# A decoder block with mixture of experts on one core: the last run's up-projection moved behind the down-projection of the run before

## The chip, the cores and the metric

The kernel runs on 1 core of one Trainium2 chip. The metric is the device time of one execution in microseconds (us). TensorE (PE) multiplies matrices and loads its stationary operand in instructions of its own (PEld), VectorE (DVE) and ScalarE (ACT) read the results from the accumulation banks and do the elementwise work, GpSimd (POOL) issues the gathers and scatters, SyncE (SP) issues the large transfers.

## What is computed

One decoder layer on 512 tokens of width 1024 in float32: a mixer, a cross attention, and a mixture of 32 experts of which each token takes 4, each followed by an addition to the residual `x`. The change touches only the experts and the last norm. Cut to what matters:

```python
def expert_block(args):
    xb, e = args
    u = xb @ w_up[e] + b_up[e]                      # 1024 -> 2 x 1024
    glu = jnp.minimum(u[:, :D_FF], SWIGLU_LIMIT)
    lin = jnp.clip(u[:, D_FF:], -SWIGLU_LIMIT, SWIGLU_LIMIT)
    act = glu * jax.nn.sigmoid(SWIGLU_ALPHA * glu) * (lin + 1.0)
    return act @ w_down[e] + b_down[e]              # 1024 -> 1024
...
y = y_pad.reshape(cap, D)[dest] * gate[order][:, None].astype(t.dtype)
return jax.ops.segment_sum(y, tok, num_segments=N).reshape(B, S, D)
...
x = x + moe_ffn(rms_norm(x, norm_ffn_g[l]), w_router[l], b_router[l],
                w_up[l], b_up[l], w_down[l], b_down[l])
return rms_norm(x, norm_final_g)
```

## The kernel before

**Runs.** The mixer, the cross attention and the router take the first third of the time. Then come 32 runs, one for each expert, in an order computed from the number of tokens each expert got (`order_i`). A run has 96 token slots (wide: part A of 64 and part B of 32) or 64 (narrow: part A alone). Runs 29 and 30 are wide, run 31, the last (`LAST`), is narrow. Experts with more tokens than slots would get an extra run in a loop behind the last one; in the profiled execution that loop is branched around.

**What a run does.** GpSimd gathers the rows of its tokens (`gather`, L731 to L740), TensorE transposes them (`rows_T`), ScalarE and VectorE copy them back (`rows_out_A`, `rows_out_B`). The up-projection (`up_first`, `up_pair`, L901 to L932) multiplies them with 8 chunks of weights into banks 0 to 2. SwiGLU (`swiglu`, L1850 to L1877) is on VectorE, with the sigmoid on ScalarE (`gates`). TensorE transposes the result (`hidden_T`, L874 to L885), ScalarE copies part A back (`hidden_out_A`, L1439), VectorE part B (`hidden_out_B`, L1882). The down-projection (`down`, L940 to L975) multiplies with 4 chunks into banks 3 and 4. ScalarE scales the result with the gates (`results`, L1449 and L1452), VectorE adds the two halves of part B (`results_B`, L1886 to L1897), and GpSimd adds the rows to `acc_rows` in the chip's main memory with an indirect transfer (`scatter`, L742 to L756); `acc_rows` begins as the residual. "Up-31" below is the up-projection of run 31, "down-30" the down-projection of run 30.

**Order of the engines.** Every engine has its order written out by hand, and they meet in counting semaphores. An iteration of run r on TensorE (L1195) is: first pair of chunks of up-(r+1), transposes of run r's hidden rows, the rest of up-(r+1), down-r. So SwiGLU of run r+1 runs while TensorE does down-r. On VectorE the iteration (L1942) does `results_B` of run r-1 and the selector for down-r, then the copy of run r's part B, then SwiGLU of run r+1.

**Transfers.** Each chunk is 1 MB (128 rows of 8 KB). SP issues them all on one queue in the order in which TensorE uses them (`next_chunks`, L569 to L586; L592 to L599): up-(n+1), down-n. They go around 16 slots (`moe_slot`, L311 to L319): slots 0 and 1 are `ring[4]` and `ring[5]`, 8 to 11 are `ring[0]` to `ring[3]`, the others lie in `arena`, `x_res` and `actT`, which are free by then. A chunk's issue waits until the chunk 16 places ahead of it has been used (`chunk_used`). The selectors `sel_up` and `sel_down` pick an expert's bias with a small bf16 matmul ahead of a projection.

**The end.** When the scatter of run 30 is done, GpSimd raises `all_added`, and SP reloads the sums into `x_fin` (`reload`, L601 to L604), which lies in `ring[0]` and `ring[1]`: four blocks of 128 tokens and 512 KB. Run 31 is not scattered: ScalarE puts its scaled rows into `y_last`, and TensorE spreads them over the tokens with a 0/1 matrix `pick31` (L1235), which VectorE makes (L1974, L1975). For the blocks 1 and 3 TensorE adds the reloaded sums by a multiplication with the identity (L1241), for the blocks 0 and 2 VectorE does (L2007). ScalarE then squares and sums each block (L1267), VectorE scales it (L2015) and SP stores it (L622).

```python
def iteration(r, more=True):                    # TensorE, L1195
    up_first(r + 1, r, UP_CHUNKS)
    hidden_T(r)
...
    for pair in range(1, KT // 2):
        up_pair(r + 1, r, UP_CHUNKS, pair)
...
    down(r, r, 2 * UP_CHUNKS)
```

Of the kernel before, what the change touches and what calls it, by code (L numbers as in the profile page):

```python
# [173 lines left out]
def decoder_block(nc, A, slots=SLOTS):  # L174
    T, D = A["x"].shape[1], A["x"].shape[2]
    NB, KT = T // P, D // P
# [29 lines left out]
    with ExitStack() as ctx:  # L206
# [101 lines left out]
        memT_slot = arena[:, at_kx - 2560:at_kx - 512]  # L308
        x_fin = ring_flat[:, 0:2, :].rearrange("p s n -> p (s n)").rearrange("p (b n) -> p b n", b=NB)
        x_res_w = x_res.rearrange("p b n -> p (b n)")  # L310
# [185 lines left out]
        MAIN = NE * PER_EXPERT  # L496
        EXTRA_SLOTS = (0, 1, 2, 3, 4, 5, 6, 7, 10, 11, 12, 13)

# [23 lines left out]
        def _(sp_):  # L522
# [46 lines left out]
            def next_chunks(e, up):  # L569
                for c in range(UP_CHUNKS if up else DOWN_CHUNKS):  # L570
                    n = issued[0]
                    issued[0] += 1
                    if n >= MOE_RING:
                        sp_.wait_ge(chunk_used, n - MOE_RING + 1)
                    elif n == DENSE_AT:
                        ready(sp_, group_jobs[("co", 0)])
                    elif n == DENSE_AT + 2:
                        ready(sp_, group_jobs[("co", 1)])
                    elif n == DENSE_AT + DENSE_RING:
                        ready(sp_, ("router", NB - 1))  # L580
                    elif n == DENSE_AT + DENSE_RING + 1:
                        sp_.wait_ge(rows_out, 16 * 2 * NB)
                    elif n == DENSE_AT + DENSE_RING + 2:
                        sp_.wait_ge(xgT_done, 1)
                    slot = n % MOE_RING
                    sp_.dma_start(moe_slot[slot], up_chunk(e, c) if up else down_chunk(e, c)).then_inc(chunk_in[slot], 16)  # L586
# [6 lines left out]
            for n in range(1, NE):  # L593
                later = None
                if n < LAST:
                    later = sp_.value_load(order_i[0:1, n + 1:n + 2], min_val=0, max_val=NE - 1)
                    next_chunks(later, True)
                next_chunks(e, False)
                e = later  # L599
# [198 lines left out]
        def _(pe):  # L798
# [136 lines left out]
            def hidden_ready(r):  # L935
                pe.wait_ge(hTA_ready, r.times(1, 1))
                if r.wide:
                    pe.wait_ge(hTB_ready, r.wides())
# [255 lines left out]

            def iteration(r, more=True):  # L1195
                up_first(r + 1, r, UP_CHUNKS)
                hidden_T(r)
                if more:
                    pe.wait_ge(idx_ready, r.times(1, 2))
                    index(r + 2)  # L1200
                for pair in range(1, KT // 2):
                    up_pair(r + 1, r, UP_CHUNKS, pair)
                if more:
                    hidden_ready(r)
                    rows_T(r + 2)
                down(r, r, 2 * UP_CHUNKS)

            for n in range(LAST - 1):
                iteration(Run(n))
            iteration(Run(LAST - 1), more=False)  # L1210
            pe.wait_ge(lists_ready, 2)
# [34 lines left out]
        def _(a):  # L1246
# [207 lines left out]

            def iteration(r, more=True):
                results(r + -1, r + -1, 2 * UP_CHUNKS)
                hidden_out_A(r)
                gates(r + 1)
                if more:
                    rows_out_A(r + 2)  # L1460

# [11 lines left out]
            for n in range(LOOP_TO, LAST - 1):  # L1473
                iteration(Run(n))
            iteration(Run(LAST - 1), more=False)
            results(Run(LAST - 1), Run(LAST - 1), 2 * UP_CHUNKS)
            hidden_out_A(Run(LAST))
# [22 lines left out]
        def _(v):  # L1500
# [338 lines left out]
            def select_down(col):  # L1839
                v.tensor_scalar(sel_down, ones[:, 0:WIDE], col, None, ALU.mult).then_inc(sel_down_ready, 1)  # L1840
# [100 lines left out]

            def iteration(r, more=True, first=False, table=False):  # L1942
                if not first:
                    select_up(r + 1, part_of_run(r + 1))
                if more:
                    e = v.value_load(order_i[0:1, bass.ds(r.times(1, 2), 1)], min_val=0, max_val=NE - 1)
                    slots_of((r + 2).wide, e, 0)
                if not first:
                    results_B(r + -1, r + -1, 2 * UP_CHUNKS)
                select_down(part_of_run(r))  # L1950
                hidden_out_B(r)
                if more:
                    rows_of(r + 2)
                if table:
                    overflow_table()
                swiglu(r + 1, r, UP_CHUNKS, r + 2 if more else None)

# [12 lines left out]
            for n in range(LOOP_TO, LAST - 1):  # L1970
                iteration(Run(n))
            iteration(Run(LAST - 1), more=False)
            v.wait_ge(pool_fills, 3)
            own(v.tensor_scalar(half_rows, half_rows, rowA_c, None, ALU.add))  # L1974
            v.tensor_scalar(pick31, half_rows, idxA_tab[:, LAST:LAST + 1], None, ALU.is_equal).then_inc(pick_last, 1)  # L1975
            results_B(Run(LAST - 1), Run(LAST - 1), 2 * UP_CHUNKS)
            select_down(part_of_run(Run(LAST)))
            hidden_out_B(Run(LAST))
# [67 lines left out]
```

## Time and profile before

| | |
|---|---|
| three runs, us | 1554.02, 1556.92, 1560.49 (median 1556.92) |
| profiled execution, first to last instruction, us | 1556.2 |
| mean granted TensorE clock, share of full | 0.993 |
| TensorE busy, us (share of the span) | 1487.3 (96%) |
| VectorE, ScalarE, GpSimd busy, us | 506.4, 247.4, 174.8 |
| read from and written to main memory | 454.46 and 16.91 MB, 303 GB/s over the span |

For the profiled execution the profile gives the span from its first to its last instruction, 1556.2 us, and no device time beside it; the median of the runs lies 0.7 us above that span. In the stage of the experts TensorE is busy in 9 tenths or more of every slice and the transfers run at 400 to 416 GB/s. A row of the timeline merges instructions of one kind that follow one another; its first two columns are start and length in us, "x16" is the count, and the bracket at the end says how long the engine had been idle and what ended that.

### The profile page before, as it was taken

Reading aid. Unit: us, or ns where it says so; the run is one execution under the profiler, and the core shown is the slowest. Engines: PE = TensorE matmul, PEld = TensorE weight load, DVE = VectorE, ACT = ScalarE, POOL = GpSimd, SP = SyncE. Lnnn points to the kernel's source line nnn. Section 1 sums busy time; section 2 is a strip of 40 time slices with the busy share of each in tenths; the row PEclk is TensorE's granted clock in tenths of the full one; section 3 lists DMA queues with packets and bytes.
Section 4 is the critical chain, followed back from the end, with each engine's and each line's share of the span. In section 5 each row is a group of like instructions: output and inputs, shape, how many; then the busy total and the mean of one; then the engine's idle time right before and its main releaser. Section 6 shows DMA issues by size and latency. Waiting matters only on the chain.

```text
span 1556.2 us, 27397 instructions
## 1 busy us (share of the span) xinstructions
PE 1487.3 (96%) x10824; PEld 617.8 (40%) x10824; DVE 506.4 (33%) x1340; ACT 247.4 (16%) x556; POOL 174.8 (11%) x191
## 2 busy tenths in 40 slices
PE   8999999999999999998999999999999999999997
PEld 4444466545554434322333333333333334334332
DVE  3224344341223544322332222332223322233223
ACT  3113433311222111100101000110001100011002
POOL 1000000070001001110101111011110112101110
PEclk9999999999999999999999999999999999999999
DMA  6211041043143889999999999999999999999995
GB/s 247 96 67 55 1 158 59 1 151 127 38 192 139 335 338 396 408 414 402 410 415 406 407 411 399 416 410 409 414 401 416 412 412 416 405 414 413 413 407 212
DMA packets 87350, 468.36 MB, mean 301 GB/s; under 512 B 12174, under 2 KB 12274, under 8 KB 37984
## 3 DMA queue, kind: packets, MB, share of 16 engines
q1 hardware_dynamic: 76056, 443.73, 70.2%
q0 software_dynamic: 11104, 22.93, 5.6%
q8 instruction: 88, 1.44, 0.4%
q14 instruction: 30, 0.25, 0.0%
q10 hardware_dynamic: 72, 0.02, 0.0%
HBM read 454.46 MB, written 16.91 MB: 303 GB/s over the span
## 4 chain that ended last, share of the span: by engine, by line
PE 45%; SPq 30%; DMA 19%; issue 2%; DVE 2%; ACT 1%; POOL 0%; DVEq 0%; ACTq 0%; POOLq 0%
SPq L586 30%; PE banks L848 24%; DMA ring<-in_w_down 10%; PE banks L908 6%; DMA ring<-in_w_up 4%; PE banks L963 3%; PE banks L930 2%; DMA x_res<-in_w_up 2%; DMA arena<-in_w_up 2%; PE banks L973 1%; PE banks L1133 1%; PE banks L1116 1%; PE banks L1003 1%; PE banks L1045 1%; PE banks L1069 0%
## 5 line engine op out<-in xcount | busy, mean ns | idle before, releaser
L848 PE MATMUL banks<-ring,actT 128*128 128x512 f32 x448 | 200.6, 599 | 0.6 <-DVEq L466 0.5
L908 PE MATMUL banks<-arena 128*32 128x512 f32 x1544 | 173.4, 594 | 4.7 <-DMA arena<-in_w_up 4.6
L1857 DVE TENSOR_SCALAR tokA<-banks 64x512 f32<-64x512 f32 x64 | 43.7, 683 | 381.0 <-PE banks L908 373.9
L908 PE MATMUL banks<-ring,arena 128*32 128x512 f32 x1344 | 149.2, 593 | 1.6 <-DMA ring<-in_w_up 1.6
L734 POOL DMA_INDIRECT arena<-h_rows,arena x31 | 32.9, 1062 | 821.0 <-DVE arena L1828 796.5
L848 PEld LDWEIGHTS banks<-ring,actT 128*128 128x128 f32 x448 | 83.8, 193 | 94.6 <-issue 92.5
L1432 ACT ACTIVATE tokA<-tokA 128x512 f32<-128x512 f32 x32 | 20.2, 630 | 482.8 <-DVE tokA L1857 482.8
L963 PE MATMUL banks<-ring,arena 128*32 128x512 f32 x768 | 93.7, 593 | 2.7 <-DMA ring<-in_w_down 2.4
L930 PE MATMUL banks<-ring,arena 128*32 128x512 f32 x656 | 84.3, 614 | 11.2 <-DMA ring<-in_w_up 11.2
L963 PE MATMUL banks<-arena 128*32 128x512 f32 x736 | 90.2, 593 | 2.1 <-DMA arena<-in_w_down 1.9
L908 PEld LDWEIGHTS banks<-arena 128*32 128x32 f32 x1544 | 47.8, 110 | 111.7 <-issue 100.1
L848 PE MATMUL banks<-actT,ring 128*128 128x512 f32 x192 | 83.5, 593 | 0.0
L908 PEld LDWEIGHTS banks<-ring,arena 128*32 128x32 f32 x1344 | 42.6, 110 | 97.5 <-issue 93.6
L908 PE MATMUL banks<-actT,arena 128*32 128x512 f32 x624 | 69.9, 593 | 0.0
L930 PE MATMUL banks<-arena 128*32 128x512 f32 x480 | 62.2, 601 | 7.7 <-DMA arena<-in_w_up 7.7
L908 PE MATMUL banks<-x_res,arena 128*32 128x512 f32 x520 | 60.4, 593 | 2.6 <-DMA x_res<-in_w_up 2.6
L848 PE MATMUL banks<-ring,tokA 128*128 128x512 f32 x128 | 56.6, 595 | 0.0
L746 POOL DMA_INDIRECT acc_rows<-arena x31 | 49.8, 1605 | 47.9 <-ACT arena L1449 39.1
L848 PEld LDWEIGHTS banks<-actT,ring 128*128 128x128 f32 x192 | 36.3, 190 | 45.4 <-issue 45.3
L1449 ACT ACTIVATE arena<-banks,arena 128x512 f32<-128x512 f32 x31 | 21.3, 688 | 194.9 <-PE banks L963 194.9
L963 PEld LDWEIGHTS banks<-ring,arena 128*32 128x32 f32 x768 | 31.2, 110 | 48.8 <-issue 21.8
L963 PEld LDWEIGHTS banks<-arena 128*32 128x32 f32 x736 | 30.2, 109 | 45.3 <-issue 20.2
(375 smaller groups left out, 1680.7 us busy)
## 6 DMA issues: line engine op xcount, KB each, us to landing
arena<-in_w_up SPq DMA_DIRECT2D x98, 1024.0 KB, 28.6
ring<-in_w_up SPq DMA_DIRECT2D x96, 1024.0 KB, 28.1
ring<-in_w_down SPq DMA_DIRECT2D x48, 1024.0 KB, 29.1
arena<-in_w_down SPq DMA_DIRECT2D x46, 1024.0 KB, 28.7
x_res<-in_w_up SPq DMA_DIRECT2D x32, 1024.0 KB, 29.6
actT<-in_w_up SPq DMA_DIRECT2D x30, 1024.0 KB, 28.8
actT<-in_w_down SPq DMA_DIRECT2D x18, 1024.0 KB, 30.1
x_res<-in_w_down SPq DMA_DIRECT2D x16, 1024.0 KB, 30.1
```

Of the source, the lines that this page charges most:

```text
L586: sp_.dma_start(moe_slot[slot], up_chunk(e, c) if up else down_chunk(e, c)).then_inc(chunk_in[slot], 16)
L734: g.indirect_dma_start(out=xgA[:, :], out_offset=None, in_=h_rows, in_offset=bass.IndirectOffsetOnAxis(ap=idxA_next[:, :], axis=0), bounds ...
L746: g.indirect_dma_start(out=acc_rows, in_=yA[:, :], out_offset=bass.IndirectOffsetOnAxis(ap=idxA_cur[:, :], axis=0), in_offset=None, bounds ...
L848: mm = pe.matmul(o, lhsT, rhs, start=(k == 0), stop=(k == KT - 1))
L908: mm = pe.matmul(bank[g][32 * t:32 * t + 32, :], lhsT, w[:, 512 * t:512 * t + 512], start=False, stop=(k == KT - 1))
L930: mm = pe.matmul(bank[g][32 * t:32 * t + 32, :], lhsT, moe_slot[slot_of(q, o + k)][:, 512 * t:512 * t + 512], start=False, stop=False)
L963: mm = pe.matmul(bank[3][rr:rr + 32, :], hTA[:, k % 4, g, k // 4, :], w[:, 512 * t:512 * t + 512], start=False, stop=(k == KT - 1))
L973: mm = pe.matmul(bank[4][rr:rr + 32, :], hTB[:, k % 4, k // 4, :], w[:, 512 * t:512 * t + 512], start=(k == 1), stop=(k >= KT - 2))
L1003: t = pe.transpose(ps(s + (half,))[:, P * kk:P * kk + P], rows[:, b, P * k:P * k + P], ident[:, :])
L1432: a.activation(sigA, gluA, ACT.Sigmoid, scale=ALPHA).then_inc(sigA_ready, 1)
L1449: a.activation(y_last if r.n == LAST else yA, bank[3][:, :], ACT.Copy, scale=gateA_tab[:, bass.ds(r.times(1), 1)]).then_inc(yA_ready, 1)
L1857: v.tensor_scalar(gluA[64 * g:64 * g + 64, :], bank[g][0:64, :], LIMIT, None, ALU.min).then_inc(gluA_ready, 1)
```

## The change

For the last two runs alone the order is turned around: down-30 now comes ahead of up-31. TensorE, ScalarE, VectorE and the order of the transfers on SP follow; the index arguments of the calls say how many chunks behind run 30's first chunk the wanted ones now stand. The two last runs are written out behind the loop, and `iteration` loses its flag `more`. `x_fin` takes two of the six slots of `ring` (2048 columns each, two blocks of tokens in a slot): before `ring[0]` and `ring[1]`, which are the slots 8 and 9 of the weights; now `ring[4]` and `ring[5]`, the slots 0 and 1 of the weights, which hold the first two chunks of down-30 in the new order. The slots of the extra runs change with it.

```diff
-        x_fin = ring_flat[:, 0:2, :].rearrange("p s n -> p (s n)").rearrange("p (b n) -> p b n", b=NB)
+        x_fin = ring_flat[:, DENSE_RING:RING, :].rearrange("p s n -> p (s n)").rearrange("p (b n) -> p b n", b=NB)
...
-        EXTRA_SLOTS = (0, 1, 2, 3, 4, 5, 6, 7, 10, 11, 12, 13)
+        EXTRA_SLOTS = tuple(range(2, 14))
...
                 later = None
+                if n == LAST - 1:
+                    next_chunks(e, False)
                 if n < LAST:
                     later = sp_.value_load(order_i[0:1, n + 1:n + 2], min_val=0, max_val=NE - 1)
                     next_chunks(later, True)
-                next_chunks(e, False)
+                if n != LAST - 1:
+                    next_chunks(e, False)
...
-            iteration(Run(LAST - 1), more=False)
+            rows_ready(Run(LAST))
+            hidden_T(Run(LAST - 1))
+            down(Run(LAST - 1), Run(LAST - 1), UP_CHUNKS)
+            up_first(Run(LAST), Run(LAST - 1), UP_CHUNKS + DOWN_CHUNKS)
+            for pair in range(1, KT // 2):
+                up_pair(Run(LAST), Run(LAST - 1), UP_CHUNKS + DOWN_CHUNKS, pair)
...
-            iteration(Run(LAST - 1), more=False)
-            results(Run(LAST - 1), Run(LAST - 1), 2 * UP_CHUNKS)
+            results(Run(LAST - 2), Run(LAST - 2), 2 * UP_CHUNKS)
+            hidden_out_A(Run(LAST - 1))
+            results(Run(LAST - 1), Run(LAST - 1), UP_CHUNKS)
+            gates(Run(LAST))
             hidden_out_A(Run(LAST))
...
-            iteration(Run(LAST - 1), more=False)
+            select_up(Run(LAST), part_of_run(Run(LAST)))
+            results_B(Run(LAST - 2), Run(LAST - 2), 2 * UP_CHUNKS)
+            select_down(part_of_run(Run(LAST - 1)))
+            hidden_out_B(Run(LAST - 1))
+            results_B(Run(LAST - 1), Run(LAST - 1), UP_CHUNKS)
+            select_down(part_of_run(Run(LAST)))
+            swiglu(Run(LAST), Run(LAST - 1), UP_CHUNKS + DOWN_CHUNKS, None)
             v.wait_ge(pool_fills, 3)
             own(v.tensor_scalar(half_rows, half_rows, rowA_c, None, ALU.add))
             v.tensor_scalar(pick31, half_rows, idxA_tab[:, LAST:LAST + 1], None, ALU.is_equal).then_inc(pick_last, 1)
-            results_B(Run(LAST - 1), Run(LAST - 1), 2 * UP_CHUNKS)
-            select_down(part_of_run(Run(LAST)))
             hidden_out_B(Run(LAST))
```

How the order of the instructions moves is shown at three places. A row is the line in the file (the changed file's lines are a few higher), the operation, the tile written and the tiles read, and a count.

TensorE before, from the last chunk of down-29 to the transposes of run 31. L921 and L949 are the bias of an up- and a down-projection; L930 and L908 are up-31, L880 and L884 the transposes of hidden rows, L963 and L973 down-projections:

```order
L973 MATMUL banks<-actT,arena 32x512 x4
L921 MATMUL banks<-arena 32x512 x4
L930 MATMUL banks<-ring,arena 32x512 x8
L880 MATMUL banks<-ident,tokA 128x128 x4
L884 MATMUL banks<-ident,tokA 128x64 x4
L908 MATMUL banks<-arena 32x512 x40
L908 MATMUL banks<-x_res,arena 32x512 x8
L949 MATMUL banks<-arena 32x512 x4
L963 MATMUL banks<-ring,arena 32x512 x8
L973 MATMUL banks<-ring,arena 32x512 x4
L1212 TENSOR_LOAD ovf
L880 MATMUL banks<-ident,tokA 128x128 x4
```

The same place after the change (L976, L966 are L973, L963; L883 and L887 the transposes; L924 the bias of up-31, L933 and L911 up-31):

```order
L976 MATMUL banks<-actT,arena 32x512 x4
L883 MATMUL banks<-ident,tokA 128x128 x4
L887 MATMUL banks<-ident,tokA 128x64 x4
L952 MATMUL banks<-arena 32x512 x4
L966 MATMUL banks<-ring,arena 32x512 x8
L976 MATMUL banks<-ring,arena 32x512 x4
L924 MATMUL banks<-arena 32x512 x4
L933 MATMUL banks<-arena 32x512 x8
L911 MATMUL banks<-x_res,arena 32x512 x8
L911 MATMUL banks<-ring,arena 32x512 x32
L1218 TENSOR_LOAD ovf
L883 MATMUL banks<-ident,tokA 128x128 x4
```

The transposes of run 30 and down-30 now stand between down-29 and up-31, and between up-31 and the transposes of run 31 there is no matmul left.

VectorE before, at the end of the runs, from the copy of run 30's part B (L1882) over SwiGLU of run 31 (L1857 to L1868) and pick31 (L1974, L1975) to the results of run 30 (L1890 to L1894) and the selector of down-31 (L1840):

```order
L1882 COPY arena<-banks 128x256
L1857 TENSOR_SCALAR tokA<-banks 64x512
L1868 TENSOR_TENSOR tokA<-tokA 128x2x128x2
L1974 TENSOR_SCALAR pbuf<-pbuf,small 128x512
L1975 TENSOR_SCALAR aT<-pbuf,arena 128x512
L1890 TENSOR_SCALAR arena<-arena 128x1
L1894 SCALAR_TENSOR_TENSOR arena<-banks,arena 64x512
L1840 TENSOR_SCALAR arena<-ones,kd_tok 128x64
```

And after the change, with the lines 7 to 11 higher:

```order
L1889 COPY arena<-banks 128x256
L1897 TENSOR_SCALAR arena<-arena 128x1
L1901 SCALAR_TENSOR_TENSOR arena<-banks,arena 64x512
L1847 TENSOR_SCALAR arena<-ones,kd_tok 128x64
L1864 TENSOR_SCALAR tokA<-banks 64x512
L1875 TENSOR_TENSOR tokA<-tokA 128x2x128x2
L1985 TENSOR_SCALAR pbuf<-pbuf,small 128x512
L1986 TENSOR_SCALAR aT<-pbuf,arena 128x512
```

The results of run 30 and the selector of down-31 went ahead of SwiGLU of run 31; pick31 stayed behind it.

SP after the change, its last issues: from down-29's last tile over down-30 and the read of the list to up-31, down-31 and the reload (rows that repeat are left out):

```order
L586 DMA actT<-in_w_down 128x2048
L586 DMA ring<-in_w_down 128x2048
L586 DMA arena<-in_w_down 128x2048
L598 TENSOR_LOAD order_i
L586 DMA arena<-in_w_up 128x2048
L586 DMA x_res<-in_w_up 128x2048
L586 DMA ring<-in_w_up 128x2048
L586 DMA x_res<-in_w_down 128x2048
L607 DMA ring<-acc_rows 128x1024 x4
```

Before, the read of the list (L596) and the eight chunks of up-31 stood ahead of down-30; the number of issues is the same.

## Rows read from the trace of the kernel before

**Rows 1.** Chain that ended last, 1486 to 1557 us: start, length, what held it

```profile
1487.22 32.01 DMA ring<-in_w_down
...
1529.05 0.70 ACT arena L1449
...
1532.43 5.44 DMA acc_rows<-arena
...
1538.38 6.61 DMA ring<-acc_rows
...
1551.92 1.28 DVE ring L2015
```

**Rows 2.** Timeline of TensorE, 1486 to 1557 us

```profile
1500.34 0.59 PE L921 MATMUL banks<-arena 128*32 128x512 bf16 x3
...
1504.52 0.66 PE L880 MATMUL banks<-ident,tokA 128*128 128x128 f32 x4
1505.10 0.46 PE L884 MATMUL banks<-ident,tokA 64*128 64x64 f32 x4
...
1516.80 1.92 PE L908 MATMUL banks<-x_res,arena 128*32 128x512 f32 x16 [0.56 <-DMA x_res<-in_w_up]
1518.54 0.40 PE L949 MATMUL banks<-arena 128*32 128x512 bf16 x4
...
1531.73 0.40 PE L949 MATMUL banks<-arena 128*32 128x512 bf16 x4 [1.36 <-ACT arena L1439]
...
1535.37 3.62 PE L963 MATMUL banks<-actT,arena 128*32 128x512 f32 x32
1540.58 3.70 PE L1235 MATMUL banks<-aT 64*128 64x512 f32 x16 [1.59 <-ACT aT L1449]
1545.03 1.98 PE L1241 MATMUL banks<-ring,ident 128*128 128x512 f32 x4 [0.74 <-DMA ring<-acc_rows]
1547.51 1.98 PE L1241 MATMUL banks<-ring,ident 128*128 128x512 f32 x4 [0.50 <-DMA ring<-acc_rows]
```

**Rows 3.** Timeline of TensorE's weight loads, 1534 to 1538 us

```profile
1536.95 0.27 PEld L963 LDWEIGHTS banks<-actT,arena 128*32 128x32 f32 x8 [0.58 <-DMA actT<-in_w_down]
```

**Rows 4.** Timeline of ScalarE, 1486 to 1557 us

```profile
1500.80 0.69 ACT L1452 ACTIVATE arena<-banks,arena 64x512 f32<-64x512 f32 x1
1505.21 0.60 ACT L1439 ACTIVATE arena<-banks 128x512 f32<-128x512 f32 x1 [3.72 <-PE banks L880]
```

**Rows 5.** Timeline of VectorE, 1486 to 1557 us

```profile
1501.52 0.74 DVE L1894 SCALAR_TENSOR_TENSOR arena<-banks,arena 64x512 f32<-64x512 f32 x1 [4.42 <-ACT arena L1452]
1502.19 0.45 DVE L1840 TENSOR_SCALAR arena<-ones,kd_tok 128x64 bf16<-128x64 f32 x1
1505.60 0.42 DVE L1882 COPY arena<-banks 128x256 f32<-128x256 f32 x1 [2.96 <-PE banks L884]
1518.79 0.68 DVE L1857 TENSOR_SCALAR tokA<-banks 64x512 f32<-64x512 f32 x1 [12.77 <-PE banks L908]
...
1522.80 1.11 DVE L1868 TENSOR_TENSOR tokA<-tokA 128x512 f32<-128x512 f32 x1
```

**Rows 6.** Windows: length, engines' busy us (instructions), granted clock, transfers' share and GB/s

```profile
232.05:233.30 1.25, 0.03 (x1) 0.06 (x1) 0.60 (x2) 0.67 (x2) 0.00 (x0) 1.00 1.05 398
...
235.00:238.50 3.50, 3.50 (x10) 2.77 (x9) 0.30 (x1) 0.78 (x4) 0.00 (x0) 0.51 0.00 0
238.50:242.00 3.50, 3.50 (x22) 2.50 (x21) 1.81 (x5) 0.00 (x0) 0.00 (x0) 1.00 0.00 0
...
549.80:551.75 1.95, 0.00 (x0) 0.01 (x1) 1.74 (x4) 0.59 (x1) 0.00 (x0) 1.00 0.99 416
552.50:555.90 3.40, 3.40 (x24) 0.92 (x20) 3.01 (x5) 1.19 (x2) 0.00 (x0) 0.50 0.53 224
556.00:559.40 3.40, 3.40 (x37) 0.94 (x29) 3.37 (x9) 0.00 (x0) 0.00 (x0) 1.00 0.00 0
...
1552.75:1556.00 3.25, 0.00 (x0) 0.00 (x0) 0.45 (x1) 0.00 (x0) 0.00 (x0) 0.50 0.71 290
```

More of the change, by code:

```diff
@@ L1193, in _, with iteration @@
             rows_T(Run(1))
-            def iteration(r, more=True):
+            def iteration(r):
                 up_first(r + 1, r, UP_CHUNKS)
                 hidden_T(r)
-                if more:
-                    pe.wait_ge(idx_ready, r.times(1, 2))
-                    index(r + 2)
+                pe.wait_ge(idx_ready, r.times(1, 2))
+                index(r + 2)
                 for pair in range(1, KT // 2):
                     up_pair(r + 1, r, UP_CHUNKS, pair)
-                if more:
-                    hidden_ready(r)
-                    rows_T(r + 2)
+                hidden_ready(r)
+                rows_T(r + 2)
                 down(r, r, 2 * UP_CHUNKS)
@@ L1453, in results, with iteration @@
                                  scale=gateB_tab[64:128, bass.ds(r.times(1), 1)]).then_inc(yB_odd_ready, 1)
-            def iteration(r, more=True):
+            def iteration(r):
                 results(r + -1, r + -1, 2 * UP_CHUNKS)
@@ L1458, in iteration @@
                 gates(r + 1)
-                if more:
-                    rows_out_A(r + 2)
+                rows_out_A(r + 2)
             a.sem_inc(yA_ready, 1)
@@ L1940, in overflow_table, with iteration @@
                 v.sem_inc(lists_ready, 1)
-            def iteration(r, more=True, first=False, table=False):
+            def iteration(r, first=False, table=False):
                 if not first:
                     select_up(r + 1, part_of_run(r + 1))
-                if more:
-                    e = v.value_load(order_i[0:1, bass.ds(r.times(1, 2), 1)], min_val=0, max_val=NE - 1)
-                    slots_of((r + 2).wide, e, 0)
+                e = v.value_load(order_i[0:1, bass.ds(r.times(1, 2), 1)], min_val=0, max_val=NE - 1)
+                slots_of((r + 2).wide, e, 0)
                 if not first:
@@ L1951, in iteration @@
                 hidden_out_B(r)
-                if more:
-                    rows_of(r + 2)
+                rows_of(r + 2)
                 if table:
                     overflow_table()
-                swiglu(r + 1, r, UP_CHUNKS, r + 2 if more else None)
+                swiglu(r + 1, r, UP_CHUNKS, r + 2)
             rows_out_B(Run(1))
```

## Prediction

> **What bounds the kernel now.** I read the chain that ended last first, then the timelines of TensorE, VectorE and ScalarE over the last 70 us, then the windows with the granted clock. Only runs 29 to 31 and the closing sums are touched, so only this stretch can move; the 1486 us ahead of it stay as they are.
>
> The chain [rows 1] reads backwards like this. The last scaling on VectorE starts at 1551.92; before it ScalarE squares the rows that TensorE summed at 1545.03 [rows 2]; TensorE had waited there for the reload of the sums (6.61 us on the DMA queues from 1538.38), the reload for the scatter of run 30 (5.44 us from 1532.43), the scatter for run 30's results (1529.05), and down-30 for its first weight chunk, which landed at 1519.23. So the chain goes through the weights until 1519 and through run 30's scatter and reload from 1529 to 1545.
>
> A second chain runs beside it, almost as late. Down-31 ends at 1538.99 (1535.37 + 3.62), ScalarE evicts it, and TensorE spreads its rows with pick31 from 1540.58, 3.70 us long, to 1544.28 [rows 2]. That is 0.7 us ahead of the reload. Whoever removes the reload from the end meets this chain at once. And it is close to its own floor: the weights of the last chunk are loaded into TensorE at 1536.95, after a wait for that chunk's transfer [rows 3], and one chunk's matmuls take about 1.9 us with their tail (3.62 us are two chunks), so TensorE could not end before 1538.85 whatever the order.
>
> **The stream of weights is not moved.** SP issues the same sixteen last chunks; only their contents are permuted (down-30 now ahead of up-31). Each goes to a slot that down-29 or older work frees, so no issue waits for anything that the change delays. Chunks number 9 to 16 land from 1519.23 [rows 1] to 1536.95 [rows 3], 7 steps in 17.72 us, 2.53 us a step. The last up-31 chunk, which was number 8 (TensorE waits 0.56 us for it until 1516.80 [rows 2]), becomes number 12: 1519.23 + 3 x 2.53 = 1526.8. SP's read of the order list moves behind four issues and adds nothing, since the transfers lag their issue by 28 us.
>
> **Down-30 comes early.** TensorE reaches it at 1500.34, where up-31 began [rows 2]. The transposes of run 30 (1504.52 to 1505.56 now, 1.04 us) come first: to 1501.4. In the old order 10 us of matmuls hid what follows, now nothing does: ScalarE is still busy with run 29 until 1501.49 and copies after that, 0.60 us [rows 4]; VectorE ends run 29's sum at 1502.26, makes the selector (0.45 us) and copies run 30's narrow half (0.42 us) [rows 5], until about 1503.0. So TensorE waits some 1.6 us. Down-30 then takes its old 10.5 us (1518.54 to 1529.05 [rows 1, 2]) to 1513.5, up-31's bias and first two chunks 4.2 us (1500.34 to 1504.52), five more chunks 1.72 us each, to 1526.3. The last chunk lands at 1526.8: the wait is swallowed, with 0.5 us to spare, and costs 0.
>
> **SwiGLU of run 31 loses its cover.** This is the main term. Old: behind up-31 TensorE had 10.5 us of down-30, and SwiGLU ran under it. New: nothing is left to do. From 1526.8: 1.92 us for the last chunk's matmuls [rows 2]; 5.19 us from their end (1518.72) to the end of VectorE's last product (1522.80 + 1.11 [rows 5]); 1.29 us from the start of the transposes to the end of ScalarE's copy (1504.52 [rows 2] to 1505.81 [rows 4]) and 0.1 for the semaphores; 7.26 us for bias and down-31 (1531.73 to 1538.99 [rows 2]). The sum is 1542.6 against 1538.99: **+3.6 us**. The queues moved past: VectorE's results of run 30 and its selector now stand ahead of this SwiGLU and are done by 1515, and the two operations for pick31 stand behind it, under down-31; ScalarE likewise.
>
> **The closing chain gets shorter.** Run 30's scatter now starts near 1515 and takes the 8.1 us from evicted results to done (1529.75 to 1537.87 [rows 1]); the reload is issued near 1523, behind the last weights on the same queue. Even if it landed only 6.6 us after the last chunk, at 1543.6, it would be there before its first use near 1544. Then the identity matmuls follow the pick31 matmuls without the waits of 0.74 and 0.50 us, the first pair about 1.0 us earlier (1540.58 + 3.44 instead of 1545.03, with eight matmuls issued every 0.43 us), and ScalarE's chain of squares, which ends the kernel, starts that much earlier: **-1.0 us**, between 0 (if another wait ends last there) and -1.7 (both waits and the overlap).
>
> **The clock.** TensorE would idle 5.2 us from 1528.7, then do about 1 us of transposes, wait again, and run down-31. The windows show what such a gap does: after idle stretches of 1.25 us (232.05 to 233.30) and 1.95 us (549.80 to 551.75) the granted clock was 0.51 and 0.50 through the next 3.5 and 3.4 us of work, that is 1.2 GHz in place of 2.4; and after the last matmul of the kernel it is 0.50 too [rows 6]. In the two low stretches TensorE started 10 and 24 matmuls, in the stretches of the same length right behind them, at full clock, 22 and 37, so a low stretch gives away 35 to 55% of its length, 1.2 to 1.9 us; I take half, 1.7. Behind a gap of 5.2 us I expect the clock to be low when work resumes. Bounds: 0, if it does not fall, as it does not at the 1.36 us wait before 1531.73 [rows 2]; and 3.4, if two such stretches are worked through. I take **+2.0**: one stretch, plus the transposes in front of it.
>
> The wait of 1.6 us before down-30 is of the size of those two gaps, so it can bring a low stretch as well: 1.7 us lost, less the 0.5 to spare, at most 1.2 at the end. Three waits of this size stand in these rows, two of them with a fall, one without; I take **+0.3**. The Trainium skill (TensorE: Matmul & The Clock Gate, Why this matters for your kernels) warns of long idle gaps between bursts of matmuls only; by it this term would be 0 and the sum 0.3 less. The falls after 1.25 and 1.95 us speak against that, and I go by the rows.
>
> **Sum.** +3.6 - 1.0 + 2.0 + 0.3 = +4.9 us on the profiled span of 1556.2 us, 1561.1. The median of the three runs shown, 1556.92, lies 0.7 above that span: **1561.8 us**, 0.3% slower. About 0.5% (7.8 us) is what a measurement of this kernel can tell from no change, so this counts as the same.
>
> **Rivals.**
> (a) The clock does not fall, or is back before down-31. For it: after the 1.36 us wait nothing happened. Against it: the idle time is four times as long. Then +3.6 - 1.0 = +2.6: 1559.5.
> (b) Slower, beyond 0.5%: the clock stays low from the gap to the end, because after it there are only short bursts with waits between. Down-31 then takes 7.0 us more, the transposes 0.7 more, and the closing matmuls up to the first identity pair 5.4 more, with the tail after them unchanged: 3.6 - 1.0 + 7.0 + 0.7 + 5.4 = +15.7, 1572.6. Against it: both low stretches shown ended after 3.5 us of work. It decides from the point at which low clock costs 2.9 us more than I took, that is, 5.8 us more at 1.2 GHz.
> (c) A small gain: the reload's removal is all that counts, because the last up-31 chunk lands far earlier than I interpolate. The floor of TensorE's end, 1538.85, and the shorter closing give at best -0.1 - 1.0 = -1.1: 1555.8. For this the chunk would have to land before 1523.1 with the clock staying up; nothing shows that.
> (d) The change doesn't do what it says. The order on the engines shows the moves on SP, TensorE and VectorE alike, and the counts of the semaphores follow the new order, so I give it nothing of its own.
>
> **How the numbers follow.** Forecast, +3.5 to +6.5: 0.55. (a): 0.25. (b) or a part of it that passes 7.8 us, with two low stretches worked through and the closing not shortened: 0.11. (c): 0.06. What I haven't seen, on either side: 0.03. All of the forecast, (a) and most of (c) lie within 0.5%. Faster by over 0.5% would need more than the floor allows: 0.02, for the measurement alone. Slower by over 0.5%: 0.12. Same: 0.86. The range takes in (a) and the upper bounds of the clock and closing terms (3.6 + 0 + 3.4 + 1.2 = +8.2, 1565.1); as the three runs shown lie from 2.9 below to 3.6 above their median, it is opened by 2.5 at both ends: 1557.0 to 1567.6.
>
> **What would show it.** In the changed profile: TensorE with a wait of 1.6 us before down-30 near 1501.4; no wait for weights until the last up-31 chunk, at 1526 to 1527.5; an idle stretch of about 5 us behind it that VectorE ends; granted clock 0.50 when down-31 begins; down-31 ending at 1542.6 to 1545.5 instead of 1538.99; the reload landed before the pick31 matmuls, which the identity matmuls follow with no gap; the chain that ended last through SwiGLU of run 31 and down-31 in place of scatter and reload. I am wrong if the last chunk of the weights lands at another time than 1536.95 by over a microsecond, if TensorE waits for the reload at all, or if the gap behind up-31 is much shorter than 5 us.

## The result and the profile after

The changed kernel takes 1562.31 us (median of 22 runs, 1556.9 to 1565.23), the kernel before, timed beside it, 1557.23 us (22 runs, 1553.15 to 1561.61). The ratio is 1.0034, with a 95% interval of 1.0025 to 1.0042: 3.9 to 6.5 us slower, 5.1 by the medians. 1561.8 was forecast. By the bound that the prediction set, 0.5%, this is no change; with so many runs the small loss can be told from none.

The profiled execution after has a span of 1558.0 us, only 1.8 more than before's 1556.2, since one execution reaches the changed stretch some us earlier or later than another. So both are measured from one point that the change does not touch, the **seam**: the start of the last eight matmuls of down-29, at 1499.48 before (0.86 us ahead of the bias row at 1500.34 [rows 2]) and at 1495.65 after. From the seam to the end of the span, the **tail**, it is 56.7 us before and 62.35 after: 5.6 more, all of it behind the seam.

The timeline of TensorE after, from the seam on (L883 and L887 are the transposes of hidden rows, L952 and L966 bias and chunks of a down-projection, L911 up-31, L1241 the pick31 matmuls, L1247 those with the identity):

```profile
1495.65 1.24 PE L976 MATMUL banks<-actT,arena 128*32 128x512 f32 x8
1496.82 0.66 PE L883 MATMUL banks<-ident,tokA 128*128 128x128 f32 x4
...
1499.03 0.40 PE L952 MATMUL banks<-arena 128*32 128x512 bf16 x4 [1.16 <-DVE arena L1889]
...
1521.54 1.92 PE L911 MATMUL banks<-ring,arena 128*32 128x512 f32 x16 [0.86 <-DMA ring<-in_w_up]
1523.94 1.92 PE L911 MATMUL banks<-ring,arena 128*32 128x512 f32 x16 [0.48 <-DMA ring<-in_w_up]
1531.05 1.12 PE L883 MATMUL banks<-ident,tokA 128*128 128x128 f32 x4 [5.18 <-DVE tokA L1875]
1532.85 0.62 PE L952 MATMUL banks<-arena 128*32 128x512 bf16 x4 [0.69 <-ACT arena L1445]
1533.25 3.63 PE L966 MATMUL banks<-arena 128*32 128x512 f32 x16
...
1538.60 3.60 PE L966 MATMUL banks<-actT,arena 128*32 128x512 f32 x32
1543.11 3.70 PE L1241 MATMUL banks<-aT 64*128 64x512 f32 x16 [0.92 <-ACT aT L1455]
1546.75 3.70 PE L1247 MATMUL banks<-ring,ident 128*128 128x512 f32 x8
```

Read it against [rows 2]. The wait before down-30 (1499.03) is there, 1.16 us. Up-31's last two chunks are waited for, 0.86 and 0.48 us, the last until 1523.94. Then comes the gap: 5.18 us, ended by VectorE's last product of SwiGLU. Bias and down-31 take from 1532.85 to 1542.20, 9.35 us, where they took 7.26. Behind them nothing waits for the reload: the identity matmuls follow pick31 at once.

The chain that ended last, after; its end answers to [rows 1]:

```profile
1495.05 28.85 DMA ring<-in_w_up
...
1523.94 1.97 PE banks L911 x16
...
1529.94 1.06 DVE tokA L1875
...
1531.05 1.13 PE banks L883 x4
1532.20 0.61 ACT arena L1445
...
1532.85 0.62 PE banks L952 x3
1533.47 8.79 PE banks L966 x61
1542.28 0.70 ACT aT L1455
...
1543.11 3.70 PE banks L1241 x16
1546.82 1.93 PE banks L1247 x4
...
1553.64 1.28 DVE ring L2024
```

It goes from the transfer of up-31's last chunk through SwiGLU of run 31 and down-31 to the closing sums. Scatter and reload, which made up [rows 1] from 1529 to 1545, are gone from it.

Windows of 1 us in the gap and behind it, after (columns as in [rows 6]; the granted clock is the third number from the end):

```profile
1529.00:1530.00 1.00, 0.00 (x0) 0.00 (x0) 0.75 (x2) 0.00 (x0) 0.00 (x0) 1.00 0.47 197
1530.00:1531.00 1.00, 0.00 (x0) 0.00 (x0) 1.00 (x2) 0.00 (x0) 0.00 (x0) 0.63 0.32 131
...
1533.00:1534.00 1.00, 1.00 (x8) 0.20 (x7) 0.01 (x1) 0.00 (x0) 0.00 (x0) 0.50 0.19 78
...
1536.00:1537.00 1.00, 1.00 (x12) 0.19 (x5) 0.00 (x0) 0.00 (x0) 0.00 (x0) 0.50 0.18 74
1537.00:1538.00 1.00, 1.00 (x12) 0.23 (x8) 0.00 (x0) 0.00 (x0) 0.00 (x0) 0.95 0.14 57
1538.00:1539.00 1.00, 1.00 (x12) 0.23 (x8) 0.00 (x0) 0.00 (x0) 0.00 (x0) 1.00 0.02 8
```

The clock falls to 0.50 inside the gap, at about 1530.3, and is full again from about 1537.1, in the middle of down-31.

### The profile page after: what moved, and what is told of

It reads as the page before. It is cut to its first block, busy times and chain, and to the rows that moved or that the text cites. A ratio compares the mean times of both kernels' runs of the same rounds, so it can differ in the third digit from the quotient of the medians.

```text
span 1558.0 us, 27397 instructions
## 1 busy us (share of the span) xinstructions
PE 1483.8 (95%) x10824; PEld 619.7 (40%) x10824; DVE 505.9 (32%) x1340; ACT 247.6 (16%) x556; POOL 175.0 (11%) x191
## 4 chain that ended last, share of the span: by engine, by line
PE 48%; SPq 26%; DMA 20%; DVE 2%; issue 2%; ACT 1%; POOL 0%; DVEq 0%; ACTq 0%; POOLq 0%
SPq L586 26%; PE banks L851 24%; PE banks L911 9%; DMA ring<-in_w_up 7%; DMA ring<-in_w_down 6%; DMA arena<-in_w_up 4%; PE banks L966 3%; PE banks L933 3%; DMA x_res<-in_w_up 2%; PE banks L976 1%; PE banks L1136 1%; PE banks L1119 1%; PE banks L1006 1%; PE banks L1048 1%; PE banks L883 1%
## 5 line engine op out<-in xcount | busy, mean ns | idle before, releaser
L911 PE MATMUL banks<-arena 128*32 128x512 f32 x1480 | 166.1, 594 | 3.7 <-DMA arena<-in_w_up 3.7
L911 PE MATMUL banks<-ring,arena 128*32 128x512 f32 x1408 | 157.4, 594 | 2.0 <-DMA ring<-in_w_up 2.0
L966 PE MATMUL banks<-arena 128*32 128x512 f32 x768 | 96.3, 603 | 2.7 <-DMA arena<-in_w_down 2.6
L966 PE MATMUL banks<-ring,arena 128*32 128x512 f32 x736 | 90.6, 593 | 2.1 <-DMA ring<-in_w_down 2.0
L911 PEld LDWEIGHTS banks<-arena 128*32 128x32 f32 x1480 | 46.3, 110 | 105.5 <-issue 94.9
L933 PE MATMUL banks<-ring,arena 128*32 128x512 f32 x624 | 77.2, 594 | 11.0 <-DMA ring<-in_w_up 11.0
L911 PEld LDWEIGHTS banks<-ring,arena 128*32 128x32 f32 x1408 | 44.9, 110 | 103.4 <-issue 96.1
L933 PE MATMUL banks<-arena 128*32 128x512 f32 x512 | 65.7, 594 | 7.3 <-DMA arena<-in_w_up 7.2
L911 PE MATMUL banks<-actT,arena 128*32 128x512 f32 x624 | 70.6, 597 | 2.0 <-DMA actT<-in_w_up 2.0
L911 PE MATMUL banks<-x_res,arena 128*32 128x512 f32 x520 | 60.6, 592 | 3.3 <-DMA x_res<-in_w_up 3.3
L966 PEld LDWEIGHTS banks<-arena 128*32 128x32 f32 x768 | 32.2, 111 | 48.9 <-issue 20.1
L966 PEld LDWEIGHTS banks<-ring,arena 128*32 128x32 f32 x736 | 31.3, 110 | 44.9 <-issue 18.5
```

The lines of the kernel that those rows point to most:

```text
L911: mm = pe.matmul(bank[g][32 * t:32 * t + 32, :], lhsT, w[:, 512 * t:512 * t + 512], start=False, stop=(k == KT - 1))
L933: mm = pe.matmul(bank[g][32 * t:32 * t + 32, :], lhsT, moe_slot[slot_of(q, o + k)][:, 512 * t:512 * t + 512], start=False, stop=False)
L966: mm = pe.matmul(bank[3][rr:rr + 32, :], hTA[:, k % 4, g, k // 4, :], w[:, 512 * t:512 * t + 512], start=False, stop=(k == KT - 1))
```

## Experiments

The theory to be tested: the loss is SwiGLU's 5.2 us without cover and the low clock behind that gap; the closing gives back a part. The rivals: the slots of the sums, the branch around the extra runs or the transfers set the end, and the clock only shows beside it. Every run was timed in five rounds against the kernel before. The table gives what the profiled executions show: the start of up-31's last chunk behind the seam, the transposes of run 31 with ScalarE's copy, bias and down-31, from the end of down-31 to the end of the span (the closing), and the tail. Each row is one profiled execution; the changed kernel, profiled twice, differs from itself by 1.2 us in the tail.

| us | last up-31 chunk | transposes, copy | bias, down-31 | closing | tail |
|---|---|---|---|---|---|
| before | - | - | 7.26 | 17.2 | 56.7 |
| changed | 28.3 | 1.80 | 9.35 | 15.8 | 62.35 |
| changed, again | 27.9 | 1.81 | 8.24 | 16.1 | 61.1 |
| 11 fillers | 28.0 | 1.29 | 7.27 | 15.9 | 63.9 |
| 5 fillers | 27.7 | 1.35 | 7.27 | 16.1 | 59.5 |
| 4 fillers, short SwiGLU | 28.7 | 1.28 | 7.27 | 16.0 | 58.7 |
| scatter held back | 26.5 | 1.81 | 9.44 | 18.3 | 63.2 |
| 5 fillers, no scatter | 27.0 | 1.34 | 7.27 | 15.8 | 58.5 |
| no scatter | 27.4 | 1.81 | 9.65 | 16.3 | 62.2 |
| old order: slots alone | - | - | 7.27 | 17.1 | 56.9 |
| old order: no scatter | - | - | 7.26 | 16.5 | 55.8 |
| old order: no branch either | - | - | 7.26 | 15.7 | 55.8 |

**Filling the gap, too full.** Eleven matmuls with the identity into a bank that nobody reads, behind up-31 on TensorE:

```diff
             for pair in range(1, KT // 2):
                 up_pair(Run(LAST), Run(LAST - 1), UP_CHUNKS + DOWN_CHUNKS, pair)
+            for _ in range(11):
+                pe.matmul(bank[7][:, :], ident[:, :], xgA[:, :], start=True, stop=True)
```

> The changed kernel with eleven identity matmuls (4.7 us at full clock, into bank 7, which nobody reads) in the gap between up-31 and the transposes of run 31. I measure the tail in the trace, from the start of down-29's last group of eight matmuls to the end of the span: 56.7 us in the kernel before, 62.4 us in the changed one. Theory: the gap lowers the granted clock, and 2.5 us of the tail are the transposes and down-31 at 1.2 GHz. Then the clock stays at 1.00 from 1525 on, bias and down-31 take 7.3 us instead of 9.4, the transposes with the copy 1.4 instead of 1.8, and the tail is 59.9 us, the median 2.5 us below the changed kernel's and 2.5 above the one before. Rival: down-31 is slow for another reason (its last weights landing late, or the reload beside it): clock at 1.00, down-31 still over 9 us, tail 62 us.

Measured: 1564.56 us, ratio 1.0040 (1.0026 to 1.0054). The filler was mis-sized: one such matmul shows as two in the profile and takes 0.86 us, so TensorE was busy with it some 4 us beyond the end of SwiGLU, and the tail came out longer, against the expectation. What the run does show is the clock: it stays at 1.00 through the gap and behind it, and bias and down-31 take 7.27 us.

**SwiGLU of run 31 cut short**, to two clamps and one more, with four fillers in the shorter gap:

```diff
+                if r.n == LAST:
+                    for g in range(2):
+                        v.tensor_scalar(gluA[64 * g:64 * g + 64, :], bank[g][0:64, :], LIMIT, None, ALU.min).then_inc(gluA_ready, 1)
...
+                    v.tensor_scalar(actA, gluA, LIMIT, None, ALU.min).then_inc(actA_ready, 1)
+                    return
```

> The changed kernel with four identity matmuls in the gap, and with SwiGLU of run 31 cut down to the two clamps of the gated half and one copy: the clamp of the linear half, the factor (lin + 1) and the product with the sigmoid are left out for run 31 alone. Theory: what the new order pays for is SwiGLU of run 31 without cover. It falls from 5.1 us to about 2.2, the clock stays up, and the tail falls by 2.9 us for the SwiGLU and 2.5 us for the clock, from 62.4 to 57.0 us: about the kernel before (56.7). Rival: the end is held by the weights: then down-31 waits for its last chunks, with SwiGLU gone from the path, and the tail stays above 59 us.

Measured: 1558.33, ratio 1.0005 (0.9993 to 1.0017): by the device time no loss can be seen any more without most of SwiGLU and with a full clock; the tail, 58.7, is still 2.0 us longer than before. It is 1.7 above what was expected: the fillers ran a little past the clamps, so that the transposes begin 5.40 us after the start of the last chunk and not 7.11, the last chunk of up-31 came late (28.7 us behind the seam), and pick31 waited 1.22 us, for the branch described below.

**The scatter of run 30 held back** until run 31 has all chunks of its up-projection behind it:

```diff
+            g.wait_ge(chunk_used, MAIN - DOWN_CHUNKS)
             scatter(Run(LAST - 1))
```

> The changed kernel, with GpSimd's scatter of run 30 held until up-31 has used its last chunk. In the changed kernel the last chunk of up-31 landed 28.85 us after its issue, where the chunk in the same place of the queue took 27.6 us in the kernel before; the scatter of run 30 now runs beside these chunks. Theory: the scatter takes that 1.2 us from the weights. Then the last chunk lands 27.6 us after its issue, TensorE waits less than 0.3 us for the last two chunks of up-31 (0.86 and 0.48 us in the changed kernel), and the tail is 61.2 us, if the reload, which then starts some 10 us later, still lands before the identity matmuls. Rival 1: the landing differs by chance or by the contents of the chunks: no change, tail 62.4 us. Rival 2: the late reload is waited for: landing 1.2 us earlier, but a wait before the identity matmuls and a tail of 62 us or more.

Measured: 1561.9, ratio 1.0036 (1.0023 to 1.0049), no gain. The timeline of TensorE in this run:

```profile
1518.10 7.25 PE L912 MATMUL banks<-ring,arena 128*32 128x512 f32 x64
1530.53 1.11 PE L884 MATMUL banks<-ident,tokA 128*128 128x128 f32 x4 [5.19 <-DVE tokA L1876]
...
1545.31 3.70 PE L1242 MATMUL banks<-aT 64*128 64x512 f32 x16 [3.52 <-issue]
```

The last four chunks of up-31 now run as one row with hardly a wait, and the last is used 1.8 us earlier, counted from the seam. The transfers show what the scatter does to the weights. From 20 to 23 us behind the seam (packets, MB, share of the 16 DMA engines; q1 carries the weights, q0 the scatter) they read in the changed kernel

```profile
q1 hardware_dynamic: 83, 0.58, 48.4%
q0 software_dynamic: 93, 0.17, 30.8%
```

and with the scatter held back

```profile
q1 hardware_dynamic: 125, 0.91, 71.8%
```

In all five executions of the new order with the scatter in its place the weights get 0.58 to 0.61 MB there; without it, here and in two of the old order, 0.91 to 0.97. So the scatter takes transfer time from the weights while it runs.

The gap of 5.19 us is the same and the clock low again. And the end gives the gain back: pick31 begins 3.52 us after down-31, and no engine is named. The row of TensorE's queue says what it did then (duration in ns, start in us):

```profile
L1222 PEldq COMPARE_BRANCH  x1: 6074/6074/6074, 1539.1 to 1539.1; - x1
```

This is the branch around the loop of extra runs. It took 6.07 us, to 1545.2. From 1537 to 1541 the delayed reload kept the transfers' share at 0.94 to 1.05, in windows of 2 us, where after has 0.03 to 0.08. The idle stretch of 3.52 us does not bring the clock down, neither in it nor behind it:

```profile
1543.00:1545.00 2.00, 0.00 (x0) 0.00 (x0) 0.00 (x0) 0.85 (x1) 0.00 (x0) 1.00 0.01 4
1545.00:1547.00 2.00, 1.69 (x8) 1.00 (x10) 0.46 (x1) 0.00 (x0) 0.00 (x0) 1.00 0.03 8
```

**Parts in the old order.** First the slots of the sums alone (`x_fin` and `EXTRA_SLOTS` of the change); then also run 30's scatter left out, with the reload right behind the weights; then also the branch left out on TensorE, with the read of its count:

```diff
+        x_fin = ring_flat[:, DENSE_RING:RING, :].rearrange("p s n -> p (s n)").rearrange("p (b n) -> p b n", b=NB)
+        EXTRA_SLOTS = tuple(range(2, 14))
...
-            scatter(Run(LAST - 1))
+            g.wait_ge(cur_ready, Run(LAST - 1).times(1, 1))
...
+            sp_.wait_ge(chunk_used, MAIN - 14)
             reload(1)
...
-            with pe.If(extra > 0):
```

> The kernel before with the other part of the change alone: the reloaded sums lie in the slots 0 and 1 of the weights, the order of the runs is the old one. Theory: no instruction waits for anything else, and the time is that of the kernel before, tail 56.7 us within 0.3. Rival: the place of the sums costs or gains something by itself: the tail moves by more than 0.5 us at the reload or at the closing operations.

> The kernel before, in its old order, with the scatter of run 30 left out (its rows are missing in the sums), so that the reload is issued behind the last weights, not 8 us after the results of run 30; the sums lie in the slots 0 and 1 as in the change. Theory: the reload chain was only 0.7 us later than the chain through down-31, ScalarE and pick31, so its removal is worth 0.7 to 1.0 us at the end: no waits at the identity matmuls, tail 56.0 us in place of 56.7, the median 0.7 us below the kernel before. Rival: scatter and reload alone hold the end (15.9 us of the chain from 1529 to 1545); then their removal is worth several us, tail below 53 us.

> As the run without the scatter, and TensorE's branch around the loop for extra runs is left out too (that loop is not entered here). In the trace of the kernel before, this branch stands on TensorE's queue from 1537.0 for 3.4 us, until 1540.4, and the first pick31 matmul starts at 1540.58, 0.83 us after ScalarE had written the rows it reads. Theory: TensorE waits for its branch there, not for ScalarE; without it the pick31 matmuls start 0.15 us after ScalarE's eviction, and the tail is another 0.7 us shorter, 55.3 us. Rival: the 0.83 us are ScalarE's way to TensorE: no change, tail 56.0 us.

Measured: the slots alone 1554.18, ratio 0.9989 (0.9976 to 1.0003), tail 56.9; no scatter 1555.58, 0.9991 (0.9977 to 1.0006), tail 55.8; no branch either 1553.12, 0.9985 (0.9971 to 0.9998), tail 55.8. The slots do nothing that can be seen. Taking the reload off the end is worth 0.9 us of the tail. The branch shows in one row each. In the run with the branch:

```profile
1539.26 3.70 PE L1239 MATMUL banks<-aT 64*128 64x512 f32 x16 [1.62 <-ACT aT L1453]
```

and in the one without it:

```profile
1535.49 3.70 PE L1222 MATMUL banks<-aT 64*128 64x512 f32 x16 [0.90 <-ACT aT L1436]
```

The idle time before pick31 falls by 0.72 us, and the closing from 16.5 to 15.7. The tail is nevertheless the same, since in that execution up-31 waited longer for its weights: down-30 began 19.75 us behind the seam instead of 19.0. The tail's 55.3 was missed by that.

**Filling the gap, five fillers**, which is 4.3 us of work in the 5.2:

```diff
+            for _ in range(5):
+                pe.matmul(bank[7][:, :], ident[:, :], xgA[:, :], start=True, stop=True)
```

> The changed kernel with five multiplications by the identity (0.86 us each by the run with eleven) into an unused bank, in the gap behind up-31: 4.3 us of work in an idle stretch of 5.2. Their sums are read by nobody. Theory (the low clock behind the gap costs 2.5 us): granted clock 1.00 from 1525 to the end of down-31, transposes and copy 1.3 instead of 1.8 us, bias and down-31 7.3 instead of 9.35, and from the last eight matmuls of down-29's part B to the end of the span 59.9 us instead of 62.35; against before a ratio near 1.0018. Rival (the clock is only where the time shows, and the closing waits for something else, the branch or the reload): the clock is 1.00, but the tail stays at 61.5 or more, ratio near 1.003. The branch of TensorE, 3.4 us from about 1535, should end near 1539, ahead of its use.

Measured: 1561.44, ratio 1.0027 (1.0012 to 1.0041), tail 59.5. TensorE and windows of this run:

```profile
1527.89 1.92 PE L911 MATMUL banks<-ring,arena 128*32 128x512 f32 x16 [0.49 <-DMA ring<-in_w_up]
1529.75 4.56 PE L1218 MATMUL banks<-arena,ident 128*128 128x512 f32 x10
1535.00 0.66 PE L883 MATMUL banks<-ident,tokA 128*128 128x128 f32 x4 [0.69 <-DVE tokA L1877]
1536.35 0.40 PE L952 MATMUL banks<-arena 128*32 128x512 bf16 x4 [0.69 <-ACT arena L1447]
...
1540.01 3.61 PE L966 MATMUL banks<-actT,arena 128*32 128x512 f32 x32
```

```profile
1534.00:1535.00 1.00, 0.31 (x1) 0.00 (x1) 1.00 (x2) 0.00 (x0) 0.00 (x0) 1.00 0.42 172
...
1537.00:1538.00 1.00, 1.00 (x16) 0.36 (x12) 0.00 (x0) 0.00 (x0) 0.00 (x0) 1.00 0.30 115
```

The transposes begin 7.11 us after the start of the last chunk, exactly as in the changed kernel (1523.94 to 1531.05), so the filler neither helps nor hinders SwiGLU. From there to the end of down-31 it takes 8.62 us instead of 11.15: 2.5 us, the price of the low clock, and the tail is 2.8 shorter, as the theory had it; the rival's 61.5 is out. The ratio alone would not have decided it: its interval holds both theories, and overlaps that of the changed kernel.

**Five fillers and no scatter**, the reload issued once down-30 has used its chunks; and **no scatter without fillers**, beside **the changed kernel once more**:

```diff
+            sp_.wait_ge(chunk_used, MAIN - 12)
             reload(1)
...
-            scatter(Run(LAST - 1))
```

> The same with the scatter of run 30 left out (its rows are missing in the sums) and the reload issued as soon as down-30 has used its chunks. Theory (the scatter's descriptors beside the weights delay the last up-31 chunk by 1.8 us): the last up-31 chunk lands 26.4 us behind the seam, not 28.2, no other term moves, and the tail is 58.1 us; ratio near 1.0007. Rival (the chunk lands late because of its place in the stream): landing at 28 us, tail 59.9, the same ratio as with five fillers and the scatter.

> The changed kernel, nothing else. It tells how far the landing of the last up-31 chunk and the tail vary from one profiled execution to another: so far the landing was 28.3 us behind the seam (the last eight matmuls of down-29's part B), with fillers in the gap 27.7 to 28.7. If the landing is a property of the order, it is 27.7 to 28.7 again, the tail 61.8 to 62.8, and the clock falls to 0.50 behind the gap; if it is chance, it can lie anywhere from 26.4. Ratio near 1.0034 either way.

> The changed kernel with the scatter of run 30 left out (its rows are missing in the sums) and the reload issued as soon as down-30 has used its chunks; no filler. If the scatter delays the last up-31 chunk by 1.8 us, as holding it back suggested, the chunk lands at most 26.5 us behind the seam and the tail is 60.5; if by 0.7, as leaving it out beside five fillers suggested, 27.0 to 27.6 and 61.1 to 61.7. In both cases the clock falls to 0.50 behind the gap, and bias and down-31 take 9.3 us; ratio 1.002 to 1.003.

Measured: 1557.89, ratio 1.0007 (0.9993 to 1.0020), tail 58.5; the changed kernel again 1561.69, 1.0034 (1.0014 to 1.0053), tail 61.1; no scatter 1558.53, 1.0018 (1.0003 to 1.0033), tail 62.2. With the scatter the last chunk is used 27.7 to 28.7 us behind the seam, in five executions; with it left out at 27.0 and 27.4. The groups do not overlap, but the five alone spread over 1.0 us; that the scatter delays the chunk rests on the weights' MB above, and its size is known only roughly: leaving the scatter out gains some 0.5 to 0.9, not 1.8. Holding it back gained more (26.5, one execution). In the other two the reload stands right behind the weights on the same queue, which from 20 to 23 us behind the seam moved 1.15 and 1.17 MB, not 0.91, so the reload already runs beside the last weights there; whether it slows them was not tried. The repeated run has a second thing to show. Its windows:

```profile
1530.00:1531.00 1.00, 0.00 (x0) 0.00 (x0) 0.79 (x2) 0.11 (x1) 0.00 (x0) 0.84 0.98 406
...
1534.00:1535.00 1.00, 0.81 (x4) 0.41 (x2) 0.47 (x1) 0.15 (x1) 0.00 (x0) 0.50 0.29 123
...
1537.00:1538.00 1.00, 1.00 (x11) 0.12 (x5) 0.00 (x0) 0.00 (x0) 0.00 (x0) 0.74 0.19 78
```

The clock is low from about 1530.7 to 1537.5, in the first profile from about 1530.3 to 1537.1. But there TensorE was back at work at 1531.05, here at 1533.69, so more of the low stretch falls into the idle time, and bias and down-31 take 8.24 us, not 9.35. That the tail missed its 61.8 to 62.8 is due to this. In the run without the scatter it is the other way round, 9.65, and its tail lies above both expectations.

No run of the new order beats the kernel before. The new order with the gap filled and the scatter left out altogether is at 1.0007; the one interval wholly below 1 is that of the old order without scatter and branch, which leaves work out.

## Why the prediction was right, point by point

The forecast was +4.9 us; the two profiles of the changed kernel give +5.6 and +4.4 by the tail, the medians +5.1.

- **The stream, last chunk.** 1526.8 was interpolated from the landing times before, 27.3 us behind the seam. Measured: 28.3, and 27.9 in the second profile. This is the largest miss, +1.0 and +0.6. In the old order the transfer of run 30's scatter comes behind this place in the stream (1532.43 [rows 1]); in the new one it runs beside these chunks, where the weights moved 0.58 MB in 3 us in place of 0.91 to 0.97; with it left out the chunk is used at 27.0 and 27.4. So the term lacked the scatter. The prediction said that the stream is not moved: that holds for the issues, not for the landing. Its sign "no wait for weights until the last up-31 chunk" failed too, since the chunk before it was waited for 0.86 us; when the very last chunk of the weights landed no row tells, since nothing waited for it.
- **The wait before down-30.** 1.16 us instead of 1.6. The granted clock stayed at 1.00 behind it, so the 0.3 put there for a fall was 0. Here the Trainium skill (TensorE: Matmul & The Clock Gate, Why this matters for your kernels), which warns of long gaps, agrees with this row; the long gap of 3.52 us without a fall, shown above, does not follow it, and there the measurement decides. The prediction went by the falls after 1.25 and 1.95 us in [rows 6], which the wait of 1.36 us [rows 2] had already shown not to be the rule. It also read these falls as following the idle stretch at once. Between the first one and its low stretch, before, lie 1.7 us of work at full clock, which [rows 6] leaves out (behind the second one it is 0.7 us):

```profile
233.30:235.00 1.70, 1.64 (x8) 1.27 (x9) 0.54 (x2) 1.30 (x4) 0.00 (x0) 1.00 0.38 140
```

So these rows do not show that so short a wait by itself brings a fall. A slip without effect: the 10.5 us of down-30 were read up to 1529.05, where ScalarE's eviction begins; after, it takes 10.53 from its bias to that of up-31.
- **SwiGLU without cover.** From the start of the last chunk's matmuls to the transposes 1.92 + 5.19 = 7.11 us were predicted and 7.11 measured, in both profiles.
- **The clock.** It fell to 0.50, as said, and came back in the middle of down-31. The price was 2.5 us in the profile of after (0.45 in transposes and copy, 2.1 in bias and down-31) and 1.4 in the repeated one, against 2.0. The runs with fillers show both parts at full clock, 1.35 and 7.27. Rivals (a) and (b), no fall and a fall to the end, are both refuted by the windows; (c) needed the chunk before 1523.1, 23.6 us behind the seam, and no run came below 26.5. By the seam, down-31 was forecast to end 43.1 to 46.0 us behind it; it ended at 46.55 and 45.06.
- **The closing.** -1.4 and -1.1 instead of -1.0. The reload's waits are gone. It is issued from 1521.63 on, behind the last weights on the same queue, and the row of the transfers (count, size, median us from issue to landing; 6.7 before) shows that it takes longer but is there in time:

```profile
ring<-acc_rows SPq DMA_DIRECT2D x4, 512.0 KB, 14.7
```

That the reload's removal is worth some 0.7 to 0.9 is shown by the run in the old order without the scatter. The rest lies before pick31: ScalarE's eviction ends at 1542.98 and the matmuls start at 1543.11, where before 0.83 us lay between the two. That is the branch, which the prediction did not see.

Sum for the first profile: 4.9 + 1.0 (landing) + 0.5 (clock) - 0.3 (no fall before down-30) - 0.4 (closing) = 5.7, against 5.6 measured. For the second: 4.9 + 0.6 - 0.6 - 0.3 - 0.1 = 4.5, against 4.4. So the mechanisms that make up the loss are those that the prediction named; the scatter beside the weights and the branch it did not have. The terms' errors, up to 1 us each, partly cancelled; that the forecast lies within 0.5 us of the median is in part luck.

## What to carry to other kernels

A reordering that takes a wait off the end is paid with the cover of whatever now stands alone there: count the exposed elementwise chain first, here it was exact to 0.1 us from rows of the old kernel. Add the low clock behind the new gap to the price; here it was 1.4 to 2.8 us for 5.2 us of idleness, and cheap matmuls in the gap removed it in the traces (the device times are too coarse to tell); they have to end before the gap does. Ask also what a transfer that now starts earlier runs beside: here run 30's scatter slowed the weights that the critical path waited for. When executions reach the changed stretch at different times, measure from a point that the change cannot touch, and profile the same kernel twice before believing a difference of 1 us.

## What the runs showed of the hardware that was not expected

**A branch on TensorE's queue takes microseconds.** The branch around the loop of extra runs, which is not taken into the loop here, shows in the rows of TensorE's queue; before:

```profile
L1215 PEldq COMPARE_BRANCH  x1: 3385/3385/3385, 1537.0 to 1537.0; - x1
```

and after:

```profile
L1221 PEldq COMPARE_BRANCH  x1: 3434/3434/3434, 1539.5 to 1539.5; - x1
```

Before, it begins at 1537.0, just behind the wait for the weights of the last chunk (1536.95 [rows 3]), and ends at 1540.4, and pick31 follows at 1540.58 [rows 2], 0.83 us after ScalarE is done. After, it ends at 1542.93, about when ScalarE does (1542.98), and pick31 follows at 1543.11. In the other runs it took 3.4 to 3.9 us, and 6.07 with the reload beside it on the DMA queues. The traces show one transfer inside it: a packet of 0.02 MB on the queue that the profile calls q8 instruction, at 1538.00 before and at about 1540.5 after. In all eleven profiles with the branch it lies there, and the branch ends 2.3 to 2.7 us behind it. In ten of them it comes 1.0 to 1.6 us after the branch begins; with the reload beside it, at about 1542.75, 3.7 us after. So the longer branch is this packet coming later. In the run without the branch none lies in the last 4.5 us before pick31. That the branch waits for just this packet fits all of it, but no run took the packet away and kept the branch.

**What the same gap costs differs from execution to execution.** In four profiles the gap is 5.18 or 5.19 us, and the clock falls in each, but not at the same point of it: 2.2, 4.4, 4.6 and 5.0 us after TensorE's last matmul. The later the fall, the more the work behind the gap loses: in the same order, bias and down-31 took 8.24, 9.35, 9.44 and 9.65 us. The length of an idle stretch alone does not tell whether a fall comes: 0.69 us beside fillers and 1.16 us before down-30 brought none, and neither did 3.52 us before pick31 in the run with the scatter held back.
